# A decoder layer on 8 cores: the gated ConvFFN worked by blocks of 512 tokens, its down weights loaded alongside, and no gate ahead of the down projection

**Profiler page.** How to read it: one execution, slowest core, us unless ns; L and a number is a source line. 1 busy time by engine, 2 the same in 40 slices (tenths; PEclk the granted TensorE clock), 3 DMA queues, 4 the chain that set the end, 5 groups by cost and what they waited for, 6 DMA issues and landing times.

```text
span 1295.3 us, 17817 instructions; the slowest of 8 cores (1285.7 to 1295.3 us)
## 1 busy us (share of the span) xinstructions
PE 1053.6 (81%) x5927; PEld 494.5 (38%) x5927; DVE 721.4 (56%) x736; ACT 548.6 (42%) x758; POOL 293.1 (23%) x345
## 2 busy tenths in 40 slices
PE   2788969788787979476996999999999970599995
PEld 2344424333333434233443444444444430244442
DVE  4796858887778787229994244444444460022222
ACT  3787845656565665322233444444444430011111
POOL 3441213434434343015562000000000000000000
PEclk9999979999999999887999999999999995799998
DMA  8741021010011011748883222222222207433222
GB/s 215 171 77 18 4 42 17 9 25 17 9 25 17 10 25 37 167 161 286 292 285 99 48 33 33 34 33 36 39 33 33 33 3 138 90 114 100 99 98 86
DMA packets 35728, 100.06 MB, mean 77 GB/s; under 512 B 5528, under 2 KB 7560, under 8 KB 34712
## 3 DMA queue, kind: packets, MB, share of 16 engines
q1 hardware_dynamic: 22248, 67.95, 16.1%
q0 software_dynamic: 13392, 30.97, 15.3%
HBM read 103.39 MB, written 26.92 MB: 101 GB/s over the span
## 4 chain that ended last, share of the span: by engine, by line
PE 43%; DVE 18%; DMA 13%; issue 10%; ACT 9%; POOL 3%; SPq 1%; DVEq 1%; ACTq 1%; POOLq 0%
PE p5ua L860 3%; PE p5ub L860 3%; PE p5uc L860 3%; PE p5gb L860 3%; PE p5gd L860 3%; PE p5ga L860 3%; PE p5ud L860 3%; DMA wd<-w_down_t 3%; PE p5gc L860 3%; ACT L1286 2%; PE Ra L860 2%; PE Rd L860 2%; DMA p6xc<-x_d 2%; PE Rb L860 2%; DMA p6xb<-x_d 2%
## 5 line engine op out<-in xcount | busy, mean ns | idle before, releaser
L1629 DVE SCALAR_TENSOR_TENSOR p5acca<-p5rawa,c_cwf,p5acca 128x2048 f32<-128x2048 f32 x22 | 51.7, 2351 | 111.7 <-ACT p5acca L1286 110.6
L1629 DVE SCALAR_TENSOR_TENSOR p5accb<-p5rawb,c_cwf,p5accb 128x2048 f32<-128x2048 f32 x22 | 51.7, 2352 | 83.2 <-ACT p5accb L1286 82.0
L1279 PE MATMUL p6ba<-wd,hff 128*128 128x512 bf16 (+1 forms) x198 | 46.5, 393 | 47.6 <-DMA wd<-w_down_t 47.0
L1286 ACT ACTIVATE p6ja<-p6ya 128x1024 bf16<-128x1024 f32 (+1 forms) x9 | 9.5, 1057 | 126.5 <-DVE p6ya L1626 126.5
L1286 ACT ACT_TABLE_LOAD x37 | 47.5, 1283 | 15.7 <-DMA p1xa<-xp 5.7
L754 POOL TENSOR_TENSOR xdd<-x_tok,dec_all 128x1024 bf16<-128x1024 bf16 x16 | 35.5, 2221 | 68.2 <-DVE x_tok L1623 68.2
L741 POOL TENSOR_TENSOR tD<-x_tok,c_d 128x1024 bf16<-128x1024 bf16 x16 | 30.4, 1901 | 84.5 <-PE Y L1087 82.1
L1279 PEld LDWEIGHTS p6ba<-wd,hff 128*128 128x128 bf16 (+1 forms) x198 | 19.5, 100 | 73.6 <-issue 52.1
L1629 DVE SCALAR_TENSOR_TENSOR acca<-u,c_cws,acca 128x512 f32<-128x512 f32 x32 | 45.5, 1422 | 3.0 <-ACT acca L1286 1.0
L1629 DVE SCALAR_TENSOR_TENSOR accb<-u,c_cws,accb 128x512 f32<-128x512 f32 x32 | 43.8, 1368 | 2.7 <-ACT accb L1286 1.0
L1279 PE MATMUL p6bb<-wd,hff 128*128 128x512 bf16 (+1 forms) x198 | 44.2, 379 | 0.0
(11 more groups left out here) (705 smaller groups left out, 2648.5 us busy)
## 6 DMA issues: line engine op xcount, KB each, us to landing
wd<-w_down_t POOLq DMA_DIRECT2D x5, 1024.0 KB, 24.5
ssm_s<-oba SPq DMA_DIRECT2D x8, 512.0 KB, 5.8
ssm_s<-obb SPq DMA_DIRECT2D x8, 512.0 KB, 5.3
y_p<-p6oa SPq DMA_DIRECT2D x8, 512.0 KB, 2.9
y_p<-p6ob SPq DMA_DIRECT2D x8, 512.0 KB, 3.0
p4xa<-xp SPq DMA_DIRECT2D x6, 512.0 KB, 5.1
x_d<-p4ya SPq DMA_DIRECT2D x6, 512.0 KB, 4.4
p6xa<-x_d SPq DMA_DIRECT2D x6, 512.0 KB, 4.5
```

Of the source, the lines that this page charges most:

```text
L1279: last = e.matmul(bank[0:n, :], lhsT=b.hff[:, k, c0:c0 + n], rhs=b.wd[:, k, hf * 512:(hf + 1) * 512], start=(k == 0), stop=(k == NFT - 1))
L1286: e.activation(out=out, in_=in_, func=func, **kw).then_inc(sem, 1)
L1629: e.scalar_tensor_tensor(out=out, in0=in0, scalar=scalar, in1=in1, op0=ALU.mult, op1=op1).then_inc(sem, 1)
```

**Old kernel.**

- median of 3 runs (lowest to highest): 1300.45 us (1297.57 to 1340.99)
- the profiled execution: 1296.4 us, of which the span of core 7 is 1295.3 us
- spans of the eight cores: 1285.7 to 1295.3 us
- mean granted clock of TensorE, core 7: 0.939
- busy share of the span: PE, DVE, ACT, POOL: 81%, 56%, 42%, 23%
- up part on core 7: first matmul to last: 712.7 to 1061.1 us
- down part on core 7: first matmul: 1115.0 us

**Reference program.**

```python
def conv_ffn(u, st_ffn, w_ffn_in, ffn_conv_w, ffn_conv_b, w_down):
    gate, up = jnp.split(u @ w_ffn_in, [D_FF], axis=-1)          # D_MODEL 1024, D_FF 2816
    gate, new_st = causal_dwconv(gate, st_ffn, ffn_conv_w, ffn_conv_b)   # 3 taps over tokens
    return (jax.nn.silu(gate) * up) @ w_down, new_st
...
    x = x + f
y = rms_norm(x, norm_final_w)
```

**Change tried.** The up part goes by units of one block of 512 gate tokens and one of 512 up tokens: there are 88 (FU), the unit k being block k mod 4 of tile k div 4, and the up block of a unit is computed two units after its gate block. One place table over eight PSUM banks (`FFN_PLACES`) serves the gate blocks (g), the up blocks (u), the samples of both kinds of a tile in one bank (smp), the transposes at the end (x) and the down projection (d); whoever takes a bank waits for what had it eight places before. ScalarE and VectorE work on blocks of 512 with buffers `fraw`, `facc` and `fsg`. The last two gate columns of each tile are kept in `ftail` and transposed once, at the end. GpSimd requests one row (128 x 1024) of the down weights behind each pair of weight tiles. The gate between up and down is gone; the samples' convolution is placed behind the start of the down part, and the first three residual tiles are requested as soon as the up part's last matmul is done. Three semaphores of earlier stages are merged with others, at the same places.

```diff
 # SBUF: one fraw column buffer, blocks of 512 for facc and fsg, wd now beside them
+        self.gu = put("gu", [128, NFT, 2, NS], F32)
+        self.fraw = put("fraw", [128, 2 + T], F32)
+        self.facc = ring("facc", 2, [128, 512], F32)
+        self.fsg = ring("fsg", 3, [128, 512], BF16)
         self.wd = put("wd", [128, NFT, 1024], BF16)
...
 # PSUM: banks of the feed-forward part and of the down projection
-        self.p5g, self.p5u = banks[0:4], banks[4:8]
-        self.p6b = phase(*[("p6b" + "abcd"[j], 512) for j in range(4)])
+        self.F = phase(*[("F" + "abcdefgh"[j], 512) for j in range(8)])
...
+FU = 4 * NFT
+def ffn_places():
+    out = []
+    for k in range(FU + 2):
+        if k < FU:
+            out.append(("g", k))
+            if k % 4 == 3:
+                out.append(("smp", k // 4))
+        if k >= 2:
+            out.append(("u", k - 2))
+    out.extend([("x", q) for q in range(7)])
+    out.extend([("d", n) for n in range(2 * NT)])
+    return out
+FFN_PLACES = ffn_places()
+FFN_AT = {key: n for n, key in enumerate(FFN_PLACES)}
+def ffn_bank(ps, key):
+    return ps.F[FFN_AT[key] % 8]
...
 # sync_program
+    def x1_in(i):
+        if i == 0:
+            e.wait_ge(s.p_fs, NFT)
+        if i >= 3:
+            e.wait_ge(s.v_p4y, 2 * NT + 2 * (i - 2))
+        e.dma_start(out=b.p6x[i % 3][0:rows(i), :], in_=d.x1_rows(i)).then_inc(s.d_x[i % 3], 16)
+    for i in range(3):
+        x1_in(i)
...
-    gate(e, s, 4)
...
     for i in range(NT):
         if i >= 3:
-            e.wait_ge(s.v_p4y, 2 * NT + 2 * (i - 2))
-        e.dma_start(out=b.p6x[i % 3][0:rows(i), :], in_=d.x1_rows(i)).then_inc(s.d_x[i % 3], 16)
+            x1_in(i)
         y_out(i)
...
 # pool_program
-    for k0, k1 in WD_PARTS:
-        e.dma_start(out=b.wd[:, k0:k1, :], in_=d.w_down_t[:, k0:k1, :]).then_inc(s.d_wd, 16)
+    for m in range(NFT):
+        for which in range(2):
+            if m >= 2:
+                e.wait_ge(s.p_fs if which else s.p_fg, m - 1 if which else 5 * (m - 1))
+            g = 2 * m + which
+            e.dma_start(out=b.wrc[g % 4][:], in_=d.w_ffn_t[g]).then_inc(s.d_w[g % 4], 16)
+        e.dma_start(out=b.wd[:, m, :], in_=d.w_down_t[:, m, :]).then_inc(s.d_wd, 16)
...
 # tensor_program
+    ffn_given_up = {"g": (s.a_fraw, 1), "smp": (s.a_gu, 1), "u": (s.v_hff, 1), "x": (s.a_fx, 1), "d": (s.v_p4y, 2 * NT + 1)}
+    def ffn_place(what, n):
+        at = FFN_AT[what, n]
+        if at >= 8:
+            was, m = FFN_PLACES[at - 8]
+            e.wait_ge(ffn_given_up[was][0], m + ffn_given_up[was][1])
+        return ps.F[at % 8]
+    def ffn_gate(k):
+        m, nb = divmod(k, 4)
+        w, bank = ffn_tile(2 * m), ffn_place("g", k)
+        project(w, b.xn2T, bank, nb, 128, s.p_fg)
+        if nb == 3:
+            samples_of(w, ffn_place("smp", m), 0).then_inc(s.p_fg, 1)
+    def ffn_up(k):
+        m, nb = divmod(k, 4)
+        w, bank = ffn_tile(2 * m + 1), ffn_place("u", k)
+        project(w, b.xn2T, bank, nb, 128, s.p_fu)
+        if nb == 3:
+            samples_of(w, ffn_bank(ps, ("smp", m)), 1).then_inc(s.p_fs, 1)
+    for k in range(FU + 2):
+        if k < FU:
+            ffn_gate(k)
+        if k >= 2:
+            ffn_up(k - 2)
     for q in range(6):
+        new_rows5(q)
...
-    gate(e, s, 4)
...
+            e.wait_ge(s.d_wd, 16 * NFT)
+            e.wait_ge(s.v_hff, FU)
...
 # scalar_program: raw5 copies g(k) to fraw, first_tap5 makes facc, silu5 makes fsg,
 # ffn_samples copies the bank of samples to gu
+    for k in range(FU + 3):
+        if k < FU:
+            raw5(k)
+            first_tap5(k)
+        if 1 <= k < FU + 1:
+            silu5(k - 1)
+        if k >= 6 and (k - 6) % 4 == 0:
+            ffn_samples((k - 6) // 4)
...
 # vector_program: ffn_taps adds two taps to facc, ffn_up multiplies u(k) by fsg into hff
+    for k in range(FU + 3):
+        if 1 <= k < FU + 1:
+            ffn_taps(k - 1)
+        if k >= 3:
+            ffn_up(k - 3)
+    ffn_samples()
```

More of the change, by code:

```diff
@@ L825, in pool_program @@
     gate(e, s, 3)
[L828 to L840, removed]
-    gate(e, s, 4)
-    for k0, k1 in WD_PARTS:
-        e.dma_start(out=b.wd[:, k0:k1, :], in_=d.w_down_t[:, k0:k1, :]).then_inc(s.d_wd, 16)
+    e.memset(b.fraw[:, 0:2], 0.0).then_inc(s.l_fz, 1)
+    for m in range(NFT):
[5 more added lines that the diff above has]
+        e.dma_start(out=b.wd[:, m, :], in_=d.w_down_t[:, m, :]).then_inc(s.d_wd, 16)
     for i in range(NT):
@@ L979, in tensor_program @@
     e.wait_ge(s.l_tail, 24)
[L980 removed]
+    e.transpose(bank[0:36, 0:128], b.tails[:].rearrange("p r m -> p (r m)"), b.ident_f[:]).then_inc(s.p_sx, 1)
     gate(e, s, 1)
@@ L1217, in tensor_program @@
     gate(e, s, 3)
[L1220 to L1253, removed]
@@ new lines, in ffn_place, with ffn_tile, samples_of @@
+    def ffn_place(what, n):
[4 more added lines that the diff above has]
+        return ps.F[at % 8]
+    def ffn_tile(g):
+        wait_tile(e, s, 12 + g)
+        return b.wrc[g % 4]
+    def samples_of(w, bank, which):
+        for kk in range(8):
+            last = e.matmul(bank[:, which * NS:(which + 1) * NS], lhsT=w[:, kk, :], rhs=b.xn2T[:, kk, T:TT],
+                            start=(kk == 0), stop=(kk == 7))
+        return last
@@ new lines, in new_rows5 @@
+    def new_rows5(q):
+        bank = ffn_place("x", q)
+        e.wait_ge(s.a_gu, min(4 * q + 4, NFT))
+        for j in range(4 if q < 5 else 2):
+            last = e.transpose(bank[0:NS, j * 128:(j + 1) * 128], b.gu[:, q * 4 + j, 0, :], b.ident_f[:])
+        last.then_inc(s.p_fx, 1)
+    for k in range(FU + 2):
[3 more added lines that the diff above has]
+            ffn_up(k - 2)
+    for q in range(6):
+        new_rows5(q)
+    bank = ffn_place("x", 6)
+    e.wait_ge(s.v_ftail, NFT)
@@ L1270, in tensor_program @@
+    e.transpose(bank[0:2 * NFT, 0:128], b.ftail[:].rearrange("p r m -> p (r m)"), b.ident_f[:]).then_inc(s.p_fx, 1)
     for i in range(NT):
@@ L1553, in scalar_program @@
     gate(e, s, 3)
[L1556 to L1568, removed]
@@ L1602, in scalar_program @@
+    e.wait_ge(s.p_fx, 7)
+    act(b.fst[:], ffn_bank(ps, ("x", 6))[0:2 * NFT, 0:128], AF.Copy, s.a_fx)
     e.wait_ge(s.v_p5s, 6)
     act(b.p5sb[:], b.p5sa[:], AF.Silu, s.a_p5s)
-    for q in range(6):
-        place, n = p5g_place_s(q), 512 if q < 5 else 256
-        e.wait_ge(s.p_p5g, place + 1)
-        if q >= 2:
-            e.wait_ge(s.d_p5sf[q % 2], 16 * (q // 2))
-        act(b.p5sf[q % 2][:, 0:n], ps.p5g[place % 4][0:NS, 0:n], AF.Copy, s.a_p5g)
-    gate(e, s, 4)
     for i in range(NT):
```

224 lines of the change are left out of this document (100 added, 124 removed).

**After the run.** The edit saved 5.1% of the run time.

| | before | changed |
|---|---|---|
| median of four runs (lowest to highest), us | 1299.5 (1297.57 to 1340.99) | 1233.42 (1230.17 to 1234.32) |
| profiled execution, us | 1296.4 | 1230.17 |
| span of the slowest core, us | 1295.3 (core 7) | 1228.8 (core 3) |

The ratio is 0.949, with a 95% interval of 0.947 to 0.951: 66 us less. The forecast was 1227, with a range of 1206 to 1244.

What follows compares the result with a forecast made beforehand. TensorE's in-order work bounds the up part, with a 54 us hole before the down part. Up part to 1046.4, down start 1049.2, plus 176.6 gives 1225.8: span 69.5 us shorter, execution 1227 us, range 1206 to 1244.

Steps and rivals of the forecast that it cites:

- The hole: Between up and down part: 54 us in the chain, of which 2.8 us of transposes would be left.
- the transposes: Between up and down part: 22 transposes straight after the last samples, 2.8 us.
- The new wait: Up part: TensorE stands 0.84 us for ScalarE's samples' copy, once in each tile but the last, 17.6 us.
- The samples: Up part, TensorE's own work: 0.23 us a time, 44 times, 10.1 us.
- First gate to first down matmul: Up part 333.7 us after the first gate matmul, then 2.8 us of transposes before the down part starts.
- From there to the last output: Down part: first output after 14.3 us, output 15 at 166.0, the last output 8.63 later.
- the loop: Down part: residual load behind the previous output, then sum, norm and output, sets a pace of 10.21 us from tile 3.
- the start: First gate matmul at 712.71, costing what it did: TensorE comes cold, 2.0 us.
- (a): Up part: no new wait, TensorE never stands for the samples' bank; 1209 us, chance 0.11.
- (b): Up part: down rows or weight tiles come late, one tile a step by 1 us; 1249 us, chance 0.06.
- (c): Up and down part: TensorE's mean granted clock falls to 0.80, slower at 1328 us; chance 0.03.
- (d): Down part still waits for its weights or SyncE; with all 39 us of loading outside, 1266 us; chance 0.02.

Runs made afterwards that it cites:

- experiment 4: Changed kernel with the gate of all engines put back between up and down part, down weights still loaded in the up part: 1241.42 us in the fastest run.
- experiment 5: Changed kernel with the down weights requested in the six old pieces after the up part's last matmul, still no gate: 1280.26 us, ratio 0.984.
- experiment 6: Changed kernel with the gate of all engines back and the down weights requested behind it in six old pieces: 1287.06 us, ratio 0.990.
- experiment 2: Changed kernel with the residual load of row tile i+2 requested ahead of the output of row tile i: 1224.34 us, ratio 0.943.
- experiment 1: Changed kernel with ScalarE's copy of the samples moved from the end to the head of its unit: 1211.13 us, ratio 0.933.
- experiment 7: Changed kernel with samples' copy first, residual loads two row tiles ahead and the first two down-weight rows requested later: 1206.9 us, ratio 0.928.

**Why the prediction came out.**

**The hole** was read rightly: 54 us on the slowest core became 2.5 (forecast 2.8). Experiments 4, 5 and 6 split the difference in 8 to 9 for the gate and 41 to 42 for the load. The prediction had not priced the gate by itself; when I did, in experiment 4, I took 11 beyond the transposes, and 8 were measured.

**The new wait** was forecast for the place, the releaser and the rhythm in which it came. Its size was 0.94 for 0.84, and not each term of it was right. The raw copy starts 0.37 after the gate block's end and not 0.26 (+0.11), the tap 0.74 after the copy's start and not 0.86 (-0.12), the SiLU 0.72 after the tap's start and not 0.64 (+0.08), since the tap takes 0.81 where I took the mixer's 0.72, and the samples' copy 0.52 after the SiLU's start and not 0.49 (+0.03). Two of these cancel, by luck. The SiLU, assumed at 0.60, was 0.61. The samples take 0.20 us and not 0.23 (1053.08 - 1052.88), twice a step. So a step was 15.16 for 15.12, with one miss up and one down.

**First gate to first down matmul**: the sum was 336.5 (333.7 and 2.8), the mean of the cores 337.4, and 337.1 on core 3. The terms of core 3: +2.2 for the waits (19.8 for 17.6), -1.3 for the samples (8.8 for 10.1), -0.3 for the transposes. **From there to the last output** 174.6 were forecast and 171.1 were measured. The term is the loop: I took the 10.21 us of core 7, and outputs 2 to 15 came (1218.12 - 1088.90) / 13 = 9.94 apart on core 3. In the kernel before, core 7 had one of the longest loops of the eight (the mean is 10.06 before and 9.94 after), and 178.3 from the down part's start against a mean of 175.3. With the loop goes how long the residual load takes to land, which is a part of it: the medians are 4.3 to 4.5 us on core 7 before, where the loop is 10.2, 3.9 to 4.1 on core 3 in the changed kernel (9.94), and 4.9 to 5.7 on core 3 in experiment 5 (10.74). With the load requested ahead, in experiment 2, it landed in 4.6 to 4.9 on core 2, and the loop stayed at 9.50. Single distances also stand out without the median moving, as on core 7 of experiment 1, where four of fifteen are 10.8 to 11.4 us and the others 9.5 to 10.0. What makes a load land late is not shown.

**What was missed is the start.** I hung the sum on core 7's first gate matmul at 712.71. In the changed kernel the slowest core has its first one at 718.45:

```profile
711.20 0.63 POOL L857 DMA_DIRECT2D wrca<-w_ffn_t  x1 [0.36 <-issue]
...
718.45 3.57 PE L873 MATMUL Fa<-xn2T,wrca 128*128 128x512 bf16 x8 [8.25 <-DMA wrca<-w_ffn_t]
```

This is no cost of the change: the first gate matmul lay between 708.0 and 719.3 on the eight cores before, and between 709.6 and 718.5 after. Before, the wait for the weights and the loop differed from core to core and hid who had started late: core 7 started early and lost it again, with the longest way from mark to mark in both parts. With both parts nearly equal on all cores, the latest start decides. That is +5.7 us, against -3.4 from the loop and +0.6 before it: 1225.8 forecast for the span, 1228.8 measured. The two misses have opposite signs, and that the sum came within 3 us is in part luck. The other 3 us to the median are scatter, as the profiled run was again the lowest.

**The rivals.** (a), no wait, was refuted by the trace, and experiment 1 showed what it would have been: forecast 1209, measured 1211. (b), late weights: no wait of TensorE for a transfer after the first tile on any core; the weight tiles landed in 3.5 to 4.4 us (medians, over buffers and cores) with the down rows among them, and in 3.4 to 4.1 before. (c), the clock, wanted a mean below 0.85; the mean granted clock of a core was 0.951 to 0.959 in the four executions of the changed kernel, and in experiment 7, with TensorE at least 0.99 busy for 265 us on every core, the trace shows 1.00 on every core. By the Trainium skill's rule on the peak-current limiter ("TensorE: Matmul & The Clock Gate", section "Seeing it yourself") the die should have gone to 13/16 with all cores in dense matmuls. For the profiled executions of this kernel the measurement decides against the rule. (d) was priced at 39 us for the load; experiment 5 gave 41.3.

**What to carry to other kernels.**

Before a part is split into finer units, follow one bank or buffer through the in-order queue of the engine that frees it: the small copy behind three larger operations cost 20 us where the change as a whole gained 66, and moving one call won them back. Where a load is issued behind an output in one queue, the pace of the stage can be that of the round trip, as here with 9.94 us against TensorE's 9.48, and the distances between outputs in a trace show it. And when the waits of the cores come out even after a change, take the slowest core anew: the one that was slowest before may owe it to the waits that go.

**What the runs showed that I had not expected.**

ScalarE's tap over 512 columns took 0.81 us with a scale and a bias for each partition, and 0.72 in the mixer, where it has a scale alone. The first output of sample rows, with three residual loads of 512 KB and the final norm's weights requested ahead of it, held ScalarE's next copy back for 7.5 us in the changed kernel, and for 2.1 in experiment 4, where they were requested later. In the changed kernel it was hidden behind the down part's first matmuls; in experiment 4 it is a part of the chain that the gate waits for.
